# A hybrid decoder trunk: the first mixer's projection and the wide gates as one 512-column and one 256-column product per block

## The edit

- A1 joins the stages with the wide form; its four results per head, read from one half of a bank before, are now folded by VectorE (`fold`) and then multiplied by `rinv`. A1 has 512 weight blocks.
- The gate products of PL take the wide form, but for those of the last tile of each layer, and so 480 blocks in both layers; their results are folded too. The small products with `p` keep three.
- In A1 the second low half (`x_low(head, hh, 1)`) moves from slot 6 to slot 5 of a head on VectorE, ScalarE makes its high half ahead of the square root, and the elementwise steps of the first heads move between slots.
- The step-size softplus at the start of B1 goes over slots 4, 5 and 6 instead of slot 4 alone, with its cumulative sums in 6.
- In PL of both layers ScalarE squares each finished tile where GpSimd did; in layer 0 ScalarE makes the high half of the next operand where VectorE did. The sum of squares enters TensorE behind PL's second piece, not its first.

```diff
--- before.py
+++ after.py
@@ -52,7 +52,7 @@
 LAST_HEAD = {0: (0, 1), 1: (2, 3), 2: (4,), 3: (5,), 4: (6,), 5: (7,)}
 
 
-WIDE = ("A2", "F1", "F2", "B2")
+WIDE = ("A1", "A2", "F1", "F2", "B2")
 LAST = ((0, 4), (4, 4), (8, 4), (12, 2), (14, 2))
 GELU_C = 0.7978845608028654
 GELU_S = 0.044715 ** 0.5
@@ -220,6 +220,7 @@
         dve_own, act_own, pool_own = sem("dve_own"), sem("act_own"), sem("pool_own")
         u0_hi, square8_done = sem("u0_hi"), [sem("square8_done0"), sem("square8_done1")]
         uh_done, u_ready = sem("uh_done"), sem("u_ready")
+        tile_square = sem("tile_square")
         sumsq2_done = sem("sumsq2_done")
         yz_done = sem("yz_done")
         sumsq_done, stats_done, var_done, rinv_done = sem("sumsq_done"), sem("stats_done"), sem("var_done"), sem("rinv_done")
@@ -410,7 +411,8 @@
                     for s, v in before:
                         pe.wait_ge(s, v)
                     cols = slice(b * BLOCK, (b + 1) * BLOCK)
-                    if ph["name"] not in WIDE and not (ph["name"] == "B1" and q >= 12):
+                    gate = ph["name"] == "PL" and k < KT and not (q > 37 or q == 37 and b > 1)
+                    if ph["name"] not in WIDE and not (ph["name"] == "B1" and q >= 12 or gate):
                         mm = three(dst[:, 0:SEQ], whi[:, q % RING, cols], wlo[:, q % RING, cols], src[:, 0, k, :],
                                    src[:, 1, k, :], first, last)
                         continue
@@ -523,7 +525,7 @@
                     for q, w in enumerate(ph["widths"]):
                         piece(ph, it, q, items[done:done + w])
                         done += w
-                        if norm is not None and first and q == (5 if norm == 0 else 0 if name == "PL" else 1):
+                        if norm is not None and first and q == (5 if norm == 0 else 1):
                             pe.wait_ge(sumsq_done, sumsq_base(norm + 1))
                             if norm == 0:
                                 pe.wait_ge(sumsq2_done, 1)
@@ -672,6 +674,16 @@
                     nc.scalar.activation(gained_h[:, m, :], h[:, m, :], ACT.Copy,
                                          scale=gains[:, 6 * KT + m:6 * KT + m + 1]).then_inc(gained, 1)
 
+                def finished(m):
+
+                    layer = ph["layer"]
+                    act.wait_ge(h_done, layer * KT + m + 1)
+                    if layer == 0:
+                        nc.scalar.activation(R[next_u(3)][:, 0, m, :], h[:, m, :], ACT.Copy,
+                                             scale=gains[:, 3 * KT + m:3 * KT + m + 1]).then_inc(uh_done, 1)
+                    act.wait_ge(sumsq_done, sumsq_base(next_norm(ph)) + m + 1)
+                    nc.scalar.activation(square[:], h[:, m, :], ACT.Square).then_inc(tile_square, 1)
+
                 def gate_tanh(m):
                     act.wait_ge(bank_free, gate0 + 2 * m + 1)
                     nc.scalar.activation(swi_t[:, m % 2, :], swi_g[:, m % 2, :], ACT.Tanh).then_inc(ple_t, 1)
@@ -681,7 +693,7 @@
                     if q == 2:
                         softexp(2, dt_e, dt_w)
                         nc.scalar.activation(hpar[:, 1:2], hpar[:, 1:2], ACT.Exp).then_inc(a_exp, 1)
-                    elif q == 6:
+                    elif q == 7:
                         act.wait_ge(cs_done, 1)
                         act.dma_start(cs_dram, dt_cs).then_inc(cs_out, 16)
                         nc.scalar.activation(dt_dec, dt_cs[:, 0:CHUNK], ACT.Exp, bias=dt_cs[:, CHUNK - 1:CHUNK],
@@ -790,14 +802,18 @@
                                 nc.scalar.activation(xc[:, hh, j, :], xpad[:, j, 3:3 + SEQ], ACT.Identity,
                                                      bias=flat(apar[:, at(head * 2 + j), 4:5]),
                                                      scale=flat(apar[:, at(head * 2 + j), 3:4])).then_inc(atap_done, 1)
-                            if not (first and q < 8):
-                                chain_step(head - 1, 1 - hh, {0: 8, 1: 8, 2: 0, 3: 1, 4: 3}.get(s, s) if first else s)
+                            if not (first and q < 8) and s != 5:
+                                chain_step(head - 1, 1 - hh, {0: 8, 1: 8, 2: 0, 3: 8, 4: 1}.get(s, s) if first else s)
                             if s in ((6, 7) if first and q < 8 else (3, 5)):
                                 j = s - 6 if first and q < 8 else s // 5
                                 act.wait_ge(xc_done, head * 2 + j + 1)
                                 if not (first and q < 8):
                                     act.wait_ge(g_used, head)
                                 nc.scalar.activation(R[1][:, 0, 20 + j, :], xc[:, hh, j, :], ACT.Copy).then_inc(xc_hi, 1)
+                            if first and q == 13:
+                                chain_step(0, 0, 3)
+                            if s == 5 and not (first and q < 8):
+                                chain_step(head - 1, 1 - hh, 5)
                             if s == (2 if first and q < 8 else 4):
                                 act.wait_ge(g_landed, head * 16 + 16)
                                 if not (first and q < 8):
@@ -824,6 +840,8 @@
                                 gate_tanh(q // 5 * 2)
                             if q == n - 1:
                                 gate_tanh(KT - 1)
+                            if q % 5 in (1, 3) and q > 1:
+                                finished((q - 3) // 5 * 2 + (q % 5 == 1))
                             if ph["layer"] == 1 and q % 5 in (1, 3) and q > 1:
                                 gain((q - 3) // 5 * 2 + (q % 5 == 1))
                         if name == "B1":
@@ -927,10 +945,15 @@
                 own.link(V.tensor_tensor(w, e, r, ALU.mult))
                 own.link(V.tensor_tensor(z, w, w, ALU.mult))
 
+            def softplus_series(z, r):
+
+                own.link(V.tensor_scalar(r, z, 1.0 / 17, None, ALU.mult))
+                for c in (15, 13, 11):
+                    own.link(V.scalar_tensor_tensor(out=r, in0=r, scalar=1.0 / c, in1=z, op0=ALU.add, op1=ALU.mult))
+
             def softplus_tail(x, w, z, r):
 
-                own.link(V.tensor_scalar(r, z, 1.0 / 17, None, ALU.mult))
-                for c in (15, 13, 11, 9, 7, 5, 3):
+                for c in (9, 7, 5, 3):
                     own.link(V.scalar_tensor_tensor(out=r, in0=r, scalar=1.0 / c, in1=z, op0=ALU.add, op1=ALU.mult))
                 own.link(V.scalar_tensor_tensor(out=r, in0=r, scalar=1.0, in1=w, op0=ALU.add, op1=ALU.mult))
                 own.link(V.tensor_scalar(x, x, 0.0, None, ALU.max))
@@ -1030,6 +1053,7 @@
                 if q == 1:
                     softplus_mid(1, kt_b, kk_w, kk_z, kk_r)
                 elif q == 7:
+                    softplus_series(kk_z, kk_r)
                     softplus_tail(kt_c, kk_w, kk_z, kk_r)
                     V.tensor_scalar(lam, kt_c, -4.0, None, ALU.mult).then_inc(kk_done, 1)
                     V.tensor_scalar(apar[:, :, 5:7], apar[:, :, 5:7], 0.5, None, ALU.mult).then_inc(kk_done, 1)
@@ -1056,7 +1080,7 @@
                     dve.wait_ge(bank_free, g0 + 2 * m + 2)
                     V.scalar_tensor_tensor(out=h[:, m, :], in0=swi_g[:, j, :], scalar=0.5, in1=h[:, m, :],
                                            op0=ALU.mult, op1=ALU.add).then_inc(h_done, 1)
-                    if ph["layer"] == 0:
+                    if ph["layer"] == 0 and m == KT - 1:
                         dve.wait_ge(h_done, done)
                         u_split(3, m, m + 2 * KT + 1, next_u(3))
                 if name == "B1" and ph["half"] == 0:
@@ -1081,7 +1105,10 @@
                     elif q == 3:
                         softplus_mid(2, dt_e, dt_w, dt_z, dt_r)
                     elif q == 4:
+                        softplus_series(dt_z, dt_r)
+                    elif q == 5:
                         softplus_tail(dt_v, dt_w, dt_z, dt_r)
+                    elif q == 6:
                         dve.wait_ge(a_exp, 1)
                         own.link(V.tensor_scalar(dt_x, dt_v, hpar[:, 1:2], -1.0, ALU.mult, ALU.mult))
                         V.tensor_tensor_scan(dt_cs[:, 0:CHUNK], dt_one[:, 0:CHUNK], dt_x[:, 0:CHUNK], 0.0, ALU.mult, ALU.add
@@ -1190,11 +1217,9 @@
                                     x_low(head, hh, 0)
                                 if s == 5:
                                     gates_low(head)
-                                if s == 6:
                                     x_low(head, hh, 1)
-                                if first and s == 4:
-                                    chain_step(head - 1, 1 - hh, 2)
-                                chain_step(head - 1, 1 - hh, 8 if first and s == 2 else s)
+                                for step in ({2: (), 4: (), 5: (2, 4), 6: (5, 6)}.get(s, (s,)) if first else (s,)):
+                                    chain_step(head - 1, 1 - hh, step)
 
                             group = ({4: 0, 5: 1, 6: 2, 7: 3} if first and q < 8 else {1: 0, 3: 1, 5: 2, 7: 3}).get(s)
```

(26 more changed lines are left out.)

## What the kernel has to compute

```python
def rglru_mixer(u, ...):                      # layer 0
    xy = u @ w_in                             # 2048 x 4096
    xr, yg = jnp.split(xy, 2, axis=-1)
    yg = gelu(yg)
    xr = causal_dwconv(xr, conv_w, conv_b)
    r, i = sigmoid(per-head 256x256 products of xr + bias), twice
    a = exp(-8 * r * softplus(-lam))
    hs = scan(a, sqrt(1 - a*a) * (i * xr))
    return (hs * yg) @ w_out

def reference(...):
    for i in range(2):
        u = rmsnorm(h, norm_mix_g[i])
        h = h + (rglru_mixer if i == 0 else ssd_mixer)(u, ...)
        h = h + swiglu(rmsnorm(h, norm_ffn_g[i]), ...)
        gate = sigmoid(rmsnorm(h, norm_ple_g[i]) @ ple_w_gate[i])     # 2048 x 2048
        h = h + gate * (p[i] @ ple_w_proj[i])                         # 256 x 2048
    return rmsnorm(h, final_norm_g)

def ssd_mixer(...):                           # layer 1
    dt = softplus(dt + dt_bias)               # the "step sizes", then a cumulative sum per chunk
    ...
```

## The kernel as it stood

| | |
|---|---|
| time, median of 3 runs | 2700.93 us (2700.21 to 2701.68) |
| the profiled execution | 2700.85 us, span 2699.1 us |
| TensorE matmul busy | 2674.1 us, 99% of the span, 17319 matmuls |
| VectorE busy | 2007.1 us, 74% |
| ScalarE busy | 1362.9 us, 50% |
| mean granted TensorE clock | 0.997 |
| DMA | 504.68 MB, mean 187 GB/s |

### Its profile

The page is one execution under the profiler, slowest core; times in us unless marked ns, Lnnn a source line. Parts: engine busy times, 40 slices in busy tenths (PEclk is TensorE's granted clock), DMA queues, the critical chain, the costliest instruction groups (busy, mean ns, idle before and its releaser), DMA issues.

```text
span 2699.1 us, 48826 instructions
## 1 busy us (share of the span) xinstructions
PE 2674.1 (99%) x17319; PEld 2424.7 (90%) x17319; DVE 2007.1 (74%) x2790; ACT 1362.9 (50%) x1832; POOL 307.0 (11%) x344
## 2 busy tenths in 40 slices
PE   8999999999999999999999999999999999999998
PEld 8999888888888889999998999988888888888897
DVE  7787776665666678888886788878666556667775
ACT  6776444444444444456664566644444444444453
POOL 1001300000000011200001000032000000001222
PEclk9999999999999999999999999999999999999999
DMA  5555565656655566655555655555555665555654
GB/s 209 186 180 183 177 199 186 190 172 191 205 191 188 194 185 192 188 178 190 186 186 183 207 178 188 186 183 189 187 189 177 185 205 193 187 187 180 188 193 137
DMA packets 154240, 504.68 MB, mean 187 GB/s; under 512 B 17104, under 2 KB 21520, under 8 KB 152976
## 3 DMA queue, kind: packets, MB, share of 16 engines
q1 hardware_dynamic: 154048, 503.14, 58.2%
q10 hardware_dynamic: 80, 0.07, 0.0%
HBM read 500.97 MB, written 2.16 MB: 186 GB/s over the span
## 4 chain that ended last, share of the span: by engine, by line
PE 96%; DVE 2%; ACT 1%; DMA 0%; issue 0%; SPq 0%; POOL 0%; DVEq 0%; POOLq 0%; ACTq 0%
PE bank L418 47%; PE bank L420 24%; PE bank L401 8%; PE bank L403 8%; PE bank L402 8%; DVE wlo L914 1%; PE bank L596 0%; DMA wraw<-in_A 0%; ACT whi L633 0%; PE bank L587 0%; PE bank L574 0%; PE bank L598 0%; PE bank L579 0%; DVE arena L1113 0%; DVE arena L934 0%
## 5 line engine op out<-in xcount | busy, mean ns | idle before, releaser
L418 PE MATMUL bank<-R,whi 128*128 128x512 f32 x5504 | 1919.9, 394 | 0.0
L914 DVE TENSOR_TENSOR wlo<-wraw,whi 128x1024 fp32r<-128x1024 f32 (+2 forms) x1008 | 1179.4, 1176 | 554.7 <-ACT whi L633 552.8
L420 PE MATMUL bank<-R,wlo 128*128 128x256 f32 x5504 | 1533.6, 279 | 0.0
L633 ACT ACTIVATE whi<-wraw 128x1024 fp32r<-128x1024 f32 (+2 forms) x1008 | 985.4, 983 | 966.0 <-PE bank L420 789.1
L418 PEld LDWEIGHTS bank<-R,whi 128*128 128x128 f32 x5504 | 1031.2, 187 | 238.3 <-issue 3.6
L420 PEld LDWEIGHTS bank<-R,wlo 128*128 128x128 f32 x5504 | 1036.9, 188 | 2.0 <-issue 1.9
L401 PE MATMUL bank<-R,whi 128*128 128x256 f32 x1856 | 528.7, 285 | 4.6 <-DVE wlo L914 4.5
L402 PE MATMUL bank<-R,whi 128*128 128x256 f32 x1856 | 525.2, 283 | 0.0
L403 PE MATMUL bank<-R,wlo 128*128 128x256 f32 x1856 | 525.2, 283 | 0.0
L401 PEld LDWEIGHTS bank<-R,whi 128*128 128x128 f32 x1856 | 355.0, 191 | 7.5 <-DVE wlo L914 5.8
L402 PEld LDWEIGHTS bank<-R,whi 128*128 128x128 f32 x1856 | 355.1, 191 | 0.2
(11 more groups left out here) (175 smaller groups left out, 1248.5 us busy)
## 6 DMA issues: line engine op xcount, KB each, us to landing
wraw<-in_F SPq DMA_DIRECT2D x352, 512.0 KB, 3.4
wraw<-in_B SPq DMA_DIRECT2D x224, 512.0 KB, 3.4
wraw<-in_A SPq DMA_DIRECT2D x96, 512.0 KB, 3.6
wraw<-in_F SPq DMA_DIRECT2D x128, 384.0 KB, 3.1
wraw<-in_F SPq DMA_DIRECT2D x128, 320.0 KB, 3.2
wraw<-in_PL SPq DMA_DIRECT2D x64, 512.0 KB, 4.2
arena<-cs_rows SPq DMA_DIRECT2D x8, 1024.0 KB, 5.6
arena<-in_gates SPq DMA_DIRECT2D x8, 512.0 KB, 3.5
```

What stands on the lines that cost most here:

```text
L418: nc.tensor.matmul(dst.rearrange("p (s t) -> p s t", s=2), whi[:, q % RING, cols], src[:, :, k, :], start=first, stop=False)
L420: mm = nc.tensor.matmul(dst[:, 0:SEQ], wlo[:, q % RING, cols], src[:, 0, k, :], start=False, stop=last)
L633: nc.scalar.activation(whi[:, slot, 0:w * BLOCK], wraw[:, slot, 0:w * BLOCK], ACT.Copy).then_inc(w_hi, 1)
L914: V.tensor_tensor(wlo[:, slot, 0:w * BLOCK], wraw[:, slot, 0:w * BLOCK], whi[:, slot, 0:w * BLOCK].bitcast(F32), ALU.subtract).then_inc(w_ ...
```

## Measured

Change in run time: +0.35%.

| | before | changed |
|---|---|---|
| time, median | 2701.2 us (2700.21 to 2702.62, 6 runs) | 2710.93 us (2708.57 to 2711.93, 6 runs) |
| ratio | | 1.0035, 95% interval 1.0025 to 1.0045 |
| span of the profiled execution | 2699.1 us | 2709.2 us |
| TensorE busy, matmuls | 2674.1 us, 17319 | 2672.6 us, 16327 |
| VectorE busy | 2007.1 us | 2024.9 us |

A forecast was written before the change was run, and what follows sets the result against it. The prediction took TensorE's pace per block to bound A1 and PL. From 2700.9 us it took 13.9 for 992 blocks and 0.5 for the split step-size chain and later sum of squares: about 2687 us, range 2680 to 2696.

The forecast's parts named there:

- Free idle time on VectorE: A1: four folds a head, 0.69 us each, fit into VectorE's 15.4 us in 100 of waiting for ScalarE's rounding, at 96% busy.
- TensorE sets the time in A1: Middle of A1: TensorE is busy without a gap, so its pace per block counts, 360 ns with three products.
- The 7 us forecast for A1: A1's part of the 13.9 us saving: 512 of the 992 blocks, at 13 to 15 ns a block.
- What a block saves: A1 and PL: the wide form saves 13 to 15 ns a block, over 992 blocks about 13.9 us.
- TensorE would keep its pace there: PL: VectorE as tight as in A1 (85% before, in layer 0), yet TensorE keeps its pace with little slack lost.
- The early heads: First heads of A1: earlier low half and moved steps against eight added folds, counted as even; an earlier loss was 5.1 us.
- The split step-size chain: Step-size softplus split over slots at the start of B1: with the later sum of squares 1 us at most, half counted.
- The later sum of squares: Sum of squares entering TensorE later in PL: with the split step-size chain 1 us at most, half counted.
- The rival named: VectorE, overfilled by folds, lets TensorE run dry in several heads, clock falling: four losses of 5.1 us, 2707 us; slower 0.06.

## Looking back

### Why the prediction was wrong

**Main cause.** The folds in A1, the first mixer's projection, made the kernel slower: four times a head VectorE has to add the two sums that the wide form leaves in a bank. VectorE and ScalarE form a ring there: VectorE finishes a head's result, ScalarE copies it and only then makes the next head's gate tanhs and, queued behind them, the rounded weights that VectorE waits for. Four folds a head lengthened the ring; a head went from 26.0 to 27.4 us, which is 7.4 us over the last five heads, another 2.7 us were lost in the heads before them, and A1 ended 10.2 us later. The net loss was 9.7 us. With the wide form kept and only the 32 folds taken out, the kernel took 2698.51 us against 2710.93 us. With A1 back in three products it took 2697.54 us. The granted clock is not the cause in A1: it was 0.97 there from 100 to 210 us, and two other kernels with the same A1 had 0.99 and ended A1 at 237.7 and 238.8 us, against 237.8 us.

**Free idle time on VectorE: this was the step that failed.** The prediction put VectorE's four folds into the 15.4 us in 100 that it spent waiting for ScalarE's rounding, and found that at 96% it would keep up. That idle time was not free. ScalarE was late with the rounding because it had waited for VectorE: before the change it stood about 4 us a head for VectorE's last result (16.0 us in four heads, 100 to 210 us). Work added to VectorE ahead of that result reached ScalarE, and through it VectorE's next piece: of 3.0 us more work in a head about half lengthened the head. The work itself was forecast well, 23.9 us a head against 23.6 us busy in the trace; it was the length of the head that was not, 27.6 us where 24.8 us was forecast. So VectorE's busy share in A1 came out at 86%, and TensorE ran dry. The run that kept the folds, gave the gate values two buffers and made ScalarE's copy of the result behind the tanhs took 2701.74 us; A1 ended 6.9 us earlier with the same work on VectorE. The Trainium skill, "PSUM — Partial Sum Buffer", section "Engine vs sequencer instructions", says that the queues of ScalarE and VectorE are strict first-in first-out. The trace agrees: ScalarE stood for 3.9 us at a copy that waited for VectorE, for the last 2.3 us of it with the products of the tanhs ready, and the tanhs and the rounding behind them came after the copy.

**TensorE sets the time in A1.** TensorE was busy without a gap there, and the prediction took its pace as what counts. It was only one of two equal lengths. With the wide form and no folds at all, a head still took 26.0 us, as before, and TensorE waited 2.3 us in 110 for VectorE's low half. The 7 us forecast for A1 were not there to be had. The head before was also read a little short, as 25.7 us: 216 matmuls at 834 in 100 us are 25.9 us, and the marks say 26.0 us.

**What a block saves.** The prediction had 13 to 15 ns. In the timeline of TensorE the starts of successive blocks, between waits, lie 360 ns apart in three products. In the wide form they lie 353 ns apart nearly throughout A1 and PL and 347 ns in F1, whose figure had been carried over. So 992 blocks could give about 7 us, not 13.9. The two paces are not tied to a stage: A2, which the change does not touch, ran at 353 ns before and at 347 ns in the changed kernel (line 418 or 420, first and last start):

```profile
L418 PE MATMUL bank<-R,whi x46: 395/398/403, 261.9 to 277.8; 128*128 128x512 f32 x46
L420 PE MATMUL bank<-R,whi x47: 391/391/391, 261.8 to 277.8; 128*128 128x512 f32 x47
```

In PL of layer 0 the wide gates gained 1.7 us over 240 blocks, 7 ns each. By the Trainium skill, "TensorE: Matmul & The Clock Gate", section "Back-to-back issue gap", the isolated gap of a single matmul of N columns is about N / 2.4 + 2.5 ns when warm; an estimate from that is 2.5 ns saved for a block, and 109 ns for 256 columns. The trace has 7 ns and 120 ns here, and the measurement decides.

**PL.** That TensorE would keep its pace there was right: it has no wait in the first PL in the changed kernel, with VectorE up to 88% busy. The gain was about half of the forecast, 1.7 us in the first PL and 1.1 us in the second by the traces. The times do not show it: with the gates of PL back in three products the kernel took 2710.39 us (five runs on another chip), and in the traced runs the first 1.7 us went behind PL, where the granted clock was 0.83 in the changed kernel and 0.91 in the other.

**The early heads, called even.** They were not even: the changed kernel was 2.7 us behind at the third head's gate products. The moved steps were worth having: with A1's form put back and all moves kept, these products came 1.9 us earlier than before (93.4 us against 95.3 us), and TensorE's waits from 60 to 80 us were 1.4 us. The folds with the wide form cost 4.6 us there (98.0 us against 93.4 us). With the low half alone put back in slot 6, TensorE stood for 9.1 us in one piece and the kernel took 2713.12 us.

**The split step-size chain, counted as a gain of 0.5 us.** The softplus of the step sizes and its sums, at the start of B1, went over three slots instead of one. That did away with one 1.3 us stop of TensorE and made a longer one, 2.9 us. The first group of B1 took 113.3 us against 108.9 us before, the whole 4.4 us that the second mixer lost. About 3.3 us of that came with the granted clock, 0.83 over 20 us around the stop: in the kernel with ScalarE's copy behind the tanhs, where the chain is split too and the stop is 2.6 us, the clock was 1.00 and the group took 110.0 us, and in the four others with the split chain the clock was 0.91 and the group took 111.6 to 112.2 us. With the chain undone it took 110.8 us and the kernel 2708.16 us, 2.8 us less than the changed one, on another chip. The store of the sums started 26.9 us behind the stage's sum of squares in the changed kernel and 22.1 us behind it before (1196.2 against 1169.3, 1183.7 against 1161.6), and the queue that loads the weights waited 3.5 us for it; but a wait of 3.3 us is there in the kernel with 110.0 us too, so it is not shown to cost anything. So the split costs between 1 and 3 us, and why the clock fell around some of the stops and not others is open. The later sum of squares, counted in the same term, did its part: two waits of TensorE of 0.4 us at the start of PL are gone.

**The rival named.** The slower side was foreseen in kind, with VectorE pushed past its time and TensorE running dry, at 2707 us, but with a chance of 0.06. The way there was another, though: the rival counts four losses of 5.1 us, each with a fall of the clock. VectorE was at 86% busy, in one stage, and the heads grew at a clock of 1.00 (27.6 us from 125.8 to 153.4 us) as at 0.94 (27.6 us in the next). That its 2707 us lie near the measured 2710.93 us is luck.

### What to carry to other kernels

Before idle time of an engine is spent, follow its wait one step further: if the engine that ends it was itself waiting for the first one, the idle time is latency in a ring, and work put ahead of the hand-over lengthens the ring (here by half of what was added). A gap-free TensorE does not prove that TensorE sets the time; here a ring of two other engines had the same length, and only the run without the cost of the faster form showed it. Do not carry what a form of matmul costs from one stretch to another as exact to 2%: the same two matmuls took 347 ns in one and 353 ns in another, and the whole gain looked for was 13 ns. And before a few us between two traces are put down to an edit, compare the granted clock of the stretch in which they lie.

### What the runs showed of the hardware

- The wide block has two paces, between waits and at a granted clock of 1.00: 353 ns nearly throughout A1 and PL, 347 ns in F1, and in A2 353 ns in the kernel before and 347 ns in the changed one. Why was not tried.
- Behind stops of TensorE of 2.4 to 3.0 us at the same place in six kernels the granted clock over 20 us was 0.83 once, 0.91 four times and 1.00 once, and the stage was longer by the time that this makes.
- A fold of 256 columns from a bank takes 689 ns on VectorE, its plain multiply from the same bank 0.42 us. The Trainium skill, "VectorE: DVE Perf Modes", section "Rules for kernel authors", calls this reduction the slowest operation of the engine; in A1 it is the slowest that gives 256 columns, but the scan is close to it, 678 ns.
- When the copy behind the tanhs freed ScalarE, the next limit was the weight load, 15.6 us of waits in 110: in the queue of loads, the load of a head's gate weights waits for VectorE (28.2 us in four heads, as in the changed kernel), and the weights stand behind it.
